# Gated convolution of a two-layer mixer block: projections as four blocks of two tiles, with both row halves under one high weight

## Chip, cores and metric

The kernel runs on one core of a Trainium2 chip. The metric is the device time of one execution in microseconds; three runs give 1208.83, 1209.06 and 1209.82, so the median is 1209.06 us.

## The reference

The reference is a chain of two networks of two layers each on 256 rows of width 1024, all in float32. The first network is a retention layer and a dilated-attention layer, each with a feed-forward part. The second is a "hybrid mixer" followed by an attention over a memory, twice; only the mixer matters here:

```python
proj = xn @ w_in
(gq, gk, gv, glr, ggate, cc, cb, ch, cgate,
 cq, ckv, kr, mgate) = jnp.split(proj, _split_points(), axis=-1)
...
u = cc * ch
conv = lax.conv_general_dilated(u, conv_w[:, None, :], window_strides=(1,), padding=[(CONV_K - 1, 0)], ...)
o_conv = cb * conv * jax.nn.silu(cgate)
...
return jnp.concatenate([o_gla, o_conv, o_mla], axis=-1) @ w_out
```

`cc`, `cb`, `ch` and `cgate` are four projections of 256 columns each. The gated linear attention gives `o_gla`, a latent attention with six heads gives `o_mla`.

## The kernel before

Every matrix product is made from three: an operand is held as a rounded high half and a low half (the remainder), and `high x high + high x low + low x high` is summed in PSUM. The weights come from HBM as one stream of chunks of up to 128 x 2048. For each chunk ScalarE rounds the high half (`split_hi`, L1491), VectorE subtracts it from the raw chunk for the low half (`split_lo`, L2069), and TensorE uses the chunk. There are three buffers: once TensorE has used chunk c, the two engines may split chunk c + 3. In their programs `passed()` waits until TensorE has used the next chunk, and `catch_up()` splits what has become free. Each engine executes its instructions in the order in which the code lists them, and waits on semaphores.

PSUM is cut into two accumulators `pair[:, 0]` and `pair[:, 1]`, each 128 x 2 x 512, which blocks of work take in turn, and four single banks `bank`. A block of TensorE may begin (`begin_block`) when what read the accumulator's earlier block has signalled `drained_a` (ScalarE) or `drained_v` (VectorE).

The four projections of the gated convolution are computed with the output columns on partitions: the weights are the stationary operand, the 256 rows of activations the moving one. Before, they are two calls of `features` per layer: each makes four tiles of 128 columns (`pairs(5, 7)` is both tiles of `cc` and `ch`, `pairs(6, 8)` both of `cb` and `cgate`) from two chunks. For every one of eight k rows and every tile there are three products of 256 columns (L650, L651, L652, in `product`).

Between the products TensorE takes turns `mla(g)` of the latent attention, after every second k row: for head g it transposes queries and keys (L1287), for head g - 1 it computes scores (L1297, L1298), for head g - 3 it transposes the probabilities (L1307), and every second turn it mixes values (L1323). ScalarE and VectorE have turns `mla(g)` of their own. VectorE's weighs the gates of head g - 2 by the reciprocal of the denominator (L2673, L2676) and takes the row maxima of head g - 1 (`softmax_max`, L2430 to L2434). ScalarE's copies the turned probabilities of head g - 3 (L1920), copies the turned queries and keys of head g (L1923), takes the exponentials of head g - 1 (L1928), and at odd g from 5 on copies a finished attention output (L1933). TensorE's scores of a head wait for the maxima of the head before, and its transposes of probabilities wait for the exponentials and for the copy of the head before.

The loop `for g in range(2, 10, 2)` in ScalarE's and VectorE's programs orders this: `mla(g)`, then extras (`gla_norm` and a split at g = 2, `gla_gate` at g = 4, `mix_out(0)` and a split at g = 8), then `passed()`, then the convolution's part, then `mla(g + 1)`, then at g = 2 and 4 a split. At g = 4 ScalarE copies `cc` out of PSUM (`c_c`, L1970) and VectorE multiplies it with `ch` (`c_u`, L2723). After the loop VectorE scales `cb` and `cgate` with the rows' reciprocal norms (`c_bg`, L2729), splits, and gates the attention outputs (L2697, L2702). GpSimd computes the reciprocal roots of the linear attention's norm (L521, L514), convolves `c_u` (L616 to L625) and multiplies with the gates (L629, L631), after which ScalarE and VectorE make the high and low half of the result (L1982, L2740) for the output projection, `to_model`. The last chunk of that projection is split on VectorE behind L2740.

The feed-forward part has another way to compute two tiles at a time, `up_tile`. The two halves of the activations stand side by side in `ahl`, so that one product of 512 columns multiplies the high weights with both halves; the low weights take one more product of 256 columns into the second half of the accumulator. The "cross" part, columns 256 to 511, is then copied out by ScalarE and added by VectorE. By default (`merged`) all low products come first (L762), then the high ones (L768). With `held`, a variant used at one place in each feed-forward part, low and high products alternate two and two (L749, L752).

Of the kernel before, what the change touches and what calls it, by code (L numbers as in the profile page):

```python
# [7 lines left out]
ALU = mybir.AluOpType  # L8
ACT = mybir.ActivationFunctionType
# [6 lines left out]
P = 128  # L16
SEQ = 256
# [4 lines left out]
RET_HEADS, RET_QK, RET_V = 4, 256, 512  # L22
# [48 lines left out]
def weight_blocks():  # L71

    r = np.arange
    blocks = []
    for h in range(RET_HEADS):
        blocks.append(("block", "ret_w_in", 0, np.concatenate([r(RET_QK) + h * RET_QK, r(RET_QK) + D + h * RET_QK]), r(KD)))
        blocks.append(("block", "ret_w_in", 0, r(RET_V) + 2 * D + h * RET_V, r(KD)))
        blocks.append(("block", "ret_w_in", 0, r(RET_V) + 4 * D + h * RET_V, r(KD)))  # L80
    blocks.append(("out", "ret_w_out", 0, r(D), r(RET_KT)))
    key_blocks = lambda l, heads: [("block", "mem_wk_2", l, np.concatenate([r(MEM_HD) + h * MEM_HD for h in heads]), r(KD))]
    blocks += key_blocks(0, SEAM_HEADS[0:1])

    def ffn(layer):
        for i in range(FF_TILES):
            cols = np.concatenate([r(P) + i * P + half * D_FF for half in range(2)])
            blocks.append(("block", "ffn_w_up", layer, cols, r(KD)))
            if i % 2 and i > 1:
                blocks.append(("out", "ffn_w_down", layer, r(D), r(2) + i - 3))  # L90
        blocks.append(("out", "ffn_w_down", layer, r(D), r(2) + 2 * (UPS - 1)))

    ffn(0)
    blocks += key_blocks(0, SEAM_HEADS[1:2])
    gw = ATT_HEADS * ATT_HD
    for b in range(PAIRS):
        at = lambda places: np.concatenate([r(ATT_HD) + g * gw + (2 * b + h) * ATT_HD for h, g in places])
        tiles = np.concatenate([at(PLACES), at(PLACES) + 2 * NG * gw]).reshape(ITEMS // 2, 2 * P)
        ups = [("block", "att_w", None, cols, r(KD)) for cols in tiles]
        values = [("block", "att_w", None, at(V_PLACES) + NG * gw, r(KD))]  # L100
        blocks += ups[:1] + values + ups[1:] if b == 0 else ups + values
    blocks.append(("out", "att_w_o", 0, r(D), r(KD)))
    blocks += key_blocks(0, SEAM_HEADS[2:3])
    ffn(1)
    part = lambda *ps: np.concatenate([r(CUT[p], CUT[p + 1]) for p in ps])
    pairs = lambda p, q: np.concatenate([r(P) + CUT[s] + u * P for u in range(2) for s in (p, q)])
    mem = r(MEM_H * MEM_HD)
    for l in range(DEPTH):
        blocks += key_blocks(l, r(MEM_H) if l else SEAM_HEADS[3:4])
        for cols in (part(9, 10), part(0, 1, 3), part(2)):  # L110
            blocks.append(("block", "w_in_2", l, cols, r(KD)))
        blocks.append(("block", "mla_w_uq_2", l, r(MLA_H * MQK), r(2)))
        blocks.append(("block", "mla_w_ukv_2", l, r(MLA_H * P), r(2)))
        for cols in (part(11, 12), part(4), pairs(5, 7), pairs(6, 8)):
            blocks.append(("block", "w_in_2", l, cols, r(KD)))
        blocks.append(("out", "w_out_2", l, r(D), np.array(MIX_TILES)))
        blocks.append(("block", "mem_wv_2", l, mem[0:2 * MEM_HD], r(KD)))
        blocks.append(("block", "mem_wq_2", l, mem, r(KD)))
        blocks.append(("block", "mem_wv_2", l, mem[2 * MEM_HD:], r(KD)))
        blocks.append(("out", "mem_wo_2", l, r(D), r(MEM_H)))  # L120
    return blocks
# [73 lines left out]
def hybrid_stack(nc, x_in, x_cols_in, wstream, cols_d, rows_in, gate_in, mem_in, mem_cols_in, pos_in, ident_d, ret_in, dil_in, sec_in, out):  # L195
# [5 lines left out]
    with ctx:  # L201
# [3 lines left out]
        def sem(name):  # L205
            return ctx.enter_context(nc.semaphore(name))
# [87 lines left out]
        m_gqk, m_gv = cut(1600, NT, 400), cut(2400, NT, GV)  # L294
        c_bg = cut(1600, 2, 2 * SEQ)
        c_b, c_g = c_bg[:, :, 0:SEQ], c_bg[:, :, SEQ:2 * SEQ]
        c_c, c_u, c_o = (cut(7776 + i * 512, 2, SEQ) for i in range(3))
        c_tap = cut(9312, SEQ)
        m_q, m_k = cut(3168, NT, MLA_H, MQK), cut(4320, NT, MLA_H, MQK)
        m_cn = cut(5728, NT, 2 * RANK)  # L300
# [75 lines left out]
        rope_ready, rope_sin, rope_tab = sem("rope_ready"), sem("rope_sin"), sem("rope_tab")  # L376
        pool_init = sem("pool_init")
        gla_pe, gla_act, gla_dve = sem("gla_pe"), sem("gla_act"), sem("gla_dve")
        conv_act, conv_pool, conv_hi = sem("conv_act"), sem("conv_pool"), sem("conv_hi")
        mem_hi, mem_lo = sem("mem_hi"), sem("mem_lo")  # L380
        keys_half = sem("keys_half")
        q_half, qh_out = sem("q_half"), sem("qh_out")
# [262 lines left out]
        def _(pe):  # L645
# [86 lines left out]
                            between.pop(0)()  # L732
                    w.chunk += 1

            def up_tile(held=None, between=(), merged=True, acts=(ahl, ahl)):

                p = begin_block("v")
                between = list(between)
# [3 lines left out]
                if held is not None:  # L742
# [12 lines left out]
                    mm.then_inc(chunk_used, 1)  # L755
                    w.chunk += 1
                    return
                if merged:
                    for k in range(KD):
                        for f in range(2):  # L760
                            sl = slice((2 * k + f) * P, (2 * k + f + 1) * P)
                            pe.matmul(pair[:, p, f, SEQ:2 * SEQ], wlo[:, slot, sl], acts[f][:, k, 0, :], start=k == 0, stop=False, skip_group_check=True)  # L762
                for k in range(KD):
                    for f in range(2):
                        both = acts[f][:, k, :, :].rearrange("p c s -> p (c s)")
                        sl = slice((2 * k + f) * P, (2 * k + f + 1) * P)
                        if merged:
                            mm = pe.matmul(pair[:, p, f, :], whi[:, slot, sl], both, start=False, stop=k == KD - 1, skip_group_check=True)  # L768
                        else:
                            mm = product(pair[:, p, f, 0:SEQ], whi[:, slot, sl], wlo[:, slot, sl], ahi[:, k, :], alo[:, k, :], k == 0, k == KD - 1)  # L770
                    if k == KD - 1:
                        mm.then_inc(chunk_used, 1)
                    if k % 2 and between:
                        between.pop(0)()
# [392 lines left out]
            for l in range(DEPTH):  # L1167
# [173 lines left out]
                gla_sums()  # L1341
                tokens("a", ahi, alo, between=[nothing, gla_turn, nothing, gla_scores])
                tokens("a", ahi, alo, between=[gla_states, nothing, lambda: (mla(0), gla_outputs(0)), lambda: (gla_outputs(1), mla(1))])
                features("v", ahi, alo, between=[lambda g=g: mla(g) for g in range(2, 6)])

                def gla_out():
                    pe.wait_ge(z_ready, RET_HEADS + l + 1)
                    turn(ocat, (0, 1), bank[:, 0, :])

                features("v", ahi, alo, between=[lambda: mla(6), lambda: mla(7), lambda: (mla(8), gla_out()), lambda: mla(9)])  # L1350

                def turn_gates(tiles, b):

# [114 lines left out]
        def _(act):  # L1468
# [354 lines left out]
            for l in range(DEPTH):  # L1823
# [138 lines left out]
                for g in range(2, 10, 2):  # L1962
                    mla(g)
                    if g == 8:
                        mix_out(0)
                        catch_up()
                    passed()
                    if g == 4:
                        p, n, _ = w.next_block("v")
                        act.activation(c_c, pair[:, p, :, 0:SEQ], ACT.Copy).then_inc(conv_act, 1)  # L1970
                    mla(g + 1)
                    if g < 6:
                        catch_up()
                p, n, _ = w.next_block("v")
                catch_up()
                mix_out(1)
                for a in range(MLA_PAIRS):
                    gated_out(a)
                act.wait_ge(drained_v[p], n)
                act.activation(c_g, c_g, ACT.Silu).then_inc(gate_ready, 1)  # L1980
                act.wait_ge(conv_pool, CONV_STEPS * (l + 1))
                act.activation(bhi[:, 3:5, :], c_o, ACT.Copy).then_inc(conv_hi, 1)  # L1982
# [77 lines left out]
        def _(dve):  # L2060
# [471 lines left out]
            for l in range(DEPTH):  # L2532
# [166 lines left out]
                def gated_out(a):  # L2699

                    dve.wait_ge(gated_hi, l * MLA_PAIRS + a + 1)
                    dve.tensor_tensor(blo[:, 5 + a, :], m_oT[a], bhi[:, 5 + a, :].bitcast(F32), ALU.subtract).then_inc(gated_lo, 1)  # L2702

                gcol = COLS["gla_norm_2"] + l * 3
                mix_tiles = (((0, 1), (gcol, gcol + 1)), ((2,), (gcol + 2,)))
                mla(1)
                for g in range(2, 10, 2):
                    mla(g)
                    if g == 2:
                        gla_norm()  # L2710
                        catch_up()
                    if g == 4:
                        gla_gate()
                    if g == 8:
                        mix_out(0)
                        catch_up()
                    passed()
                    if g != 4:
                        mla(g + 1)
                    if g == 4:  # L2720
                        p, n, _ = w.next_block("v")
                        dve.wait_ge(conv_act, l + 1)
                        dve.tensor_tensor(c_u, c_c, pair[:, p, :, SEQ:2 * SEQ], ALU.mult).then_inc(drained_v[p], 1)  # L2723
                        mla(g + 1)
                    if g < 6:
                        catch_up()
                p, n, _ = w.next_block("v")
                dve.wait_ge(spread_out, w.up("spread"))
                dve.tensor_tensor(c_bg.rearrange("p f (h s) -> p (f h) s", h=2), pair[:, p, :, :].rearrange("p f (h s) -> p (f h) s", h=2),  # L2729
                                  rstd_row[:, :].unsqueeze(1).to_broadcast([P, 4, SEQ]), ALU.mult).then_inc(drained_v[p], 1)  # L2730
                catch_up()
                gate_out(0)
                mix_out(1)
# [113 lines left out]
```

## Time and profile before

| | |
|---|---|
| median of three runs | 1209.06 us |
| the profiled execution | 1209.77 us, of which its span is 1208.0 us |
| TensorE busy | 1196.6 us, 99% |
| weight loads busy | 1061.2 us, 88% |
| VectorE busy | 862.9 us, 71% |
| ScalarE busy | 704.8 us, 58% |
| GpSimd busy | 146.6 us, 12% |
| granted TensorE clock | 0.999 of full speed over the span |

A busy share says how much of the span an engine had instructions in flight. Products of TensorE are pipelined, so that one that takes 0.28 us on the page may start 0.12 us after the one before it; the distance from start to start tells the pace. The chain of waits starts at the last instruction and goes back, at each step to what released it or to its forerunner on the same engine. It names one chain only.

### The profile page before, as it was taken

How to read it: one execution, taken by the hardware profiler on the slowest of the kernel's cores; microseconds unless marked ns; L12 is line 12 of the kernel's file. 1: busy time of each engine (PE TensorE's matmuls, PEld its weight loads, DVE VectorE, ACT ScalarE, POOL GpSimd, SP SyncE). 2: the span in 40 equal slices, each digit the busy share in tenths (PEclk: the TensorE clock that was granted, in tenths of full speed). 3: DMA queues.
4: the chain of work that ended last, by engine and by line, in shares of the span. 5: the costliest groups of instructions: out<-in, count | busy, mean ns of one | idle time of the engine just before them, and what ended most of it. 6: DMA issues, size and time to landing. Idle time of an engine off the chain costs nothing.

```text
span 1208.0 us, 19263 instructions
## 1 busy us (share of the span) xinstructions
PE 1196.6 (99%) x7614; PEld 1061.2 (88%) x7614; DVE 862.9 (71%) x1262; ACT 704.8 (58%) x1044; POOL 146.6 (12%) x185
## 2 busy tenths in 40 slices
PE   9999999999999999999999999999999999999997
PEld 8888888888888989999988888888899898999896
DVE  5566666876677898888887877677766567566665
ACT  6443345755566755555556765556676557566554
POOL 1000001200000100000000310430201511001500
PEclk9999999999999999999999999999999999999999
DMA  9644434755554644444444765654454453453331
GB/s 369 247 166 176 174 139 160 249 206 195 188 196 143 238 156 163 162 163 165 163 164 157 273 209 175 207 178 156 137 195 140 141 209 112 145 185 140 135 140 53
DMA packets 32711, 213.48 MB, mean 177 GB/s; under 512 B 3745, under 2 KB 4018, under 8 KB 11634
## 3 DMA queue, kind: packets, MB, share of 16 engines
q1 hardware_dynamic: 30546, 202.12, 48.0%
q0 software_dynamic: 1936, 9.90, 2.1%
q8 instruction: 60, 0.98, 0.3%
q10 hardware_dynamic: 144, 0.26, 0.1%
q14 instruction: 25, 0.20, 0.0%
HBM read 211.23 MB, written 1.05 MB: 176 GB/s over the span
## 4 chain that ended last, share of the span: by engine, by line
PE 97%; DVE 1%; ACT 1%; issue 1%; DMA 0%; POOL 0%; SPq 0%; ACTq 0%; DVEq 0%; POOLq 0%
PE pair L768 18%; PE pair L650 16%; PE pair L652 15%; PE pair L651 15%; PE pair L762 10%; PE bank L650 3%; PE bank L652 3%; PE bank L651 3%; PE bank L1059 1%; PE bank L886 1%; PE pair L752 1%; PE bank L1068 1%; PE bank L1081 1%; PE bank L1412 1%; PE bank L1391 1%
## 5 line engine op out<-in xcount | busy, mean ns | idle before, releaser
L2069 DVE TENSOR_TENSOR wlo<-raw,whi 128x2048 fp32r<-128x2048 f32 (+3 forms) x197 | 427.5, 2176 | 146.4 <-ACT whi L1491 145.6
L1491 ACT ACTIVATE whi<-raw 128x2048 fp32r<-128x2048 f32 (+3 forms) x197 | 358.2, 1821 | 169.5 <-PE pair L652 141.7
L768 PE MATMUL pair<-ahl,whi 128*128 128x512 f32 x832 | 208.8, 391 | 0.0
L768 PEld LDWEIGHTS pair<-ahl,whi 128*128 128x128 f32 x832 | 153.1, 188 | 29.5
L650 PE MATMUL pair<-whi,bhl 128*128 128x512 f32 (+3 forms) x416 | 150.7, 362 | 0.1
L652 PE MATMUL pair<-whi,bhl 128*128 128x512 f32 (+3 forms) x416 | 146.0, 351 | 0.0
L651 PE MATMUL pair<-wlo,bhl 128*128 128x512 f32 (+3 forms) x416 | 145.8, 351 | 0.0
L762 PE MATMUL pair<-ahl,wlo 128*128 128x256 f32 x832 | 115.2, 282 | 0.0
L762 PEld LDWEIGHTS pair<-ahl,wlo 128*128 128x128 f32 x832 | 110.6, 191 | 3.8
L650 PE MATMUL pair<-whi,ahl 128*128 128x512 f32 (+3 forms) x288 | 109.1, 379 | 0.9 <-DVE ahl L2097 0.9
L650 PE MATMUL pair<-ahl,whi 128*128 128x256 f32 x364 | 105.8, 291 | 0.5 <-issue 0.5
L652 PE MATMUL pair<-whi,ahl 128*128 128x512 f32 (+3 forms) x288 | 106.1, 368 | 0.0
L651 PE MATMUL pair<-wlo,ahl 128*128 128x512 f32 (+3 forms) x288 | 106.0, 368 | 0.0
L651 PE MATMUL pair<-ahl,whi 128*128 128x256 f32 x364 | 103.0, 283 | 0.0
L652 PE MATMUL pair<-ahl,wlo 128*128 128x256 f32 x364 | 103.0, 283 | 0.0
L650 PEld LDWEIGHTS pair<-whi,bhl 128*128 128x128 f32 x416 | 78.4, 188 | 9.6 <-issue 1.5
L652 PEld LDWEIGHTS pair<-whi,bhl 128*128 128x128 f32 x416 | 78.3, 188 | 7.6
L651 PEld LDWEIGHTS pair<-wlo,bhl 128*128 128x128 f32 x416 | 78.4, 189 | 7.4 <-issue 0.2
L650 PEld LDWEIGHTS pair<-ahl,whi 128*128 128x128 f32 x364 | 69.9, 192 | 1.9 <-issue 1.3
L651 PEld LDWEIGHTS pair<-ahl,whi 128*128 128x128 f32 x364 | 69.9, 192 | 0.2
L652 PEld LDWEIGHTS pair<-ahl,wlo 128*128 128x128 f32 x364 | 69.8, 192 | 0.0
L650 PE MATMUL bank<-whi,bhl 128*128 128x512 f32 x176 | 68.8, 391 | 0.0
(340 smaller groups left out, 1959.9 us busy)
## 6 DMA issues: line engine op xcount, KB each, us to landing
raw<-wstream_d SPq DMA_DIRECT2D x159, 1024.0 KB, 4.8
raw<-wstream_d SPq DMA_DIRECT2D x26, 768.0 KB, 4.3
arena<-mem_cols_d POOLq DMA_DIRECT2D x5, 1024.0 KB, 6.6
raw<-wstream_d SPq DMA_DIRECT2D x4, 832.0 KB, 5.8
raw<-wstream_d SPq DMA_DIRECT2D x4, 800.0 KB, 4.6
raw<-wstream_d SPq DMA_DIRECT2D x6, 512.0 KB, 3.8
gain_row<-rows_d POOLq DMA_DIRECT2D x5, 512.0 KB, 3.9
raw<-wstream_d SPq DMA_DIRECT2D x2, 576.0 KB, 3.4
```

The lines of the kernel that those rows point to most:

```text
L650: pe.matmul(out_ap, lhi, rhi, start=first, stop=False, skip_group_check=True)
L651: pe.matmul(out_ap, lhi, rlo, start=False, stop=False, skip_group_check=True)
L652: return pe.matmul(out_ap, llo, rhi, start=False, stop=last, skip_group_check=True)
L752: mm = pe.matmul(pair[:, p, f, :], whi[:, slot, sl], both, start=False, stop=k == KD - 1, skip_group_check=True)
L762: pe.matmul(pair[:, p, f, SEQ:2 * SEQ], wlo[:, slot, sl], acts[f][:, k, 0, :], start=k == 0, stop=False, skip_group_check=True)
L768: mm = pe.matmul(pair[:, p, f, :], whi[:, slot, sl], both, start=False, stop=k == KD - 1, skip_group_check=True)
L886: mm = pe.transpose(bank[:, k // 2, (k % 2 * NT + t) * P:(k % 2 * NT + t + 1) * P], x[:, t, k * P:(k + 1) * P], ident[:, :])
L1059: mm = pe.matmul(to, keys_queries[rows, 3 + i // 2, own], keys_queries[rows, i // 2, keys], start=True, stop=True)
L1068: mm = pe.transpose(bank[:, 2 * h + qt, s:s + P], d_p[h][:, qt * DIL_W + s:qt * DIL_W + s + P], ident[:, :])
L1081: pe.matmul(out_t[h].rearrange("p (q c) -> p q c", q=NT), v[:, kt, h * ATT_HD:(h + 1) * ATT_HD], pt[h][:, :, 2 * kt * P:(2 * kt + 1) * P], ...
L1491: act.activation(whi[:, n % RING, 0:width[n]], raw[:, n % RAW, 0:width[n]], ACT.Copy).then_inc(hi_ready, 1)
L2069: dve.tensor_tensor(wlo[:, n % RING, 0:width[n]], raw[:, n % RAW, 0:width[n]], whi[:, n % RING, 0:width[n]].bitcast(F32), ALU.subtract).th ...
```

## The change

The stream's order of columns changes so that each layer has four blocks of two tiles: tile u of `cc` with tile u of `ch` for u = 0, 1, then tile u of `cb` with tile u of `cgate`. The chunks are as many and as large as before. Each block is a call of `up_tile` with the new option `alternating`: per k row the two low products, then the two high ones of 512 columns. The turns `mla(2)` to `mla(9)` of TensorE stay where they were, after every second half block of k rows.

ScalarE copies the cross part of each of the four blocks, right after `passed()` in the loop (`c_cross`). VectorE gets `conv_sum` at the same place: it adds the cross part to the main part (`c_sum`), then for the first two blocks multiplies `cc` with `ch` into half of `c_u`, and for the other two scales `cb` and `cgate` into half of `c_bg`. The copy of `cc`, the one product `c_u` and the one scaling of 1024 columns go. A new semaphore `conv_gated` tells ScalarE when both scalings are done.

```diff
-    pairs = lambda p, q: np.concatenate([r(P) + CUT[s] + u * P for u in range(2) for s in (p, q)])
+    both = lambda p, q, u: np.concatenate([r(P) + CUT[s] + u * P for s in (p, q)])
...
-        for cols in (part(11, 12), part(4), pairs(5, 7), pairs(6, 8)):
+        for cols in (part(11, 12), part(4), both(5, 7, 0), both(5, 7, 1), both(6, 8, 0), both(6, 8, 1)):
...
-        c_c, c_u, c_o = (cut(7776 + i * 512, 2, SEQ) for i in range(3))
+        c_u, c_o = (cut(8288 + i * 512, 2, SEQ) for i in range(2))
+        c_cross, c_sum = [cut(at, 2, SEQ) for at in (7776, 12256)], cut(11744, 2, SEQ)
...
-            def up_tile(held=None, between=(), merged=True, acts=(ahl, ahl)):
+            def up_tile(held=None, between=(), merged=True, acts=(ahl, ahl), alternating=False):
...
-                if merged:
+
+                def low_weights(k):
+
+                    for f in range(2):
+                        sl = slice((2 * k + f) * P, (2 * k + f + 1) * P)
+                        pe.matmul(pair[:, p, f, SEQ:2 * SEQ], wlo[:, slot, sl], acts[f][:, k, 0, :], start=k == 0, stop=False, skip_group_check=True)
+
+                if merged and not alternating:
                     for k in range(KD):
-                        for f in range(2):
-                            sl = slice((2 * k + f) * P, (2 * k + f + 1) * P)
-                            pe.matmul(pair[:, p, f, SEQ:2 * SEQ], wlo[:, slot, sl], acts[f][:, k, 0, :], start=k == 0, stop=False, skip_group_check=True)
+                        low_weights(k)
                 for k in range(KD):
+                    if alternating:
+                        low_weights(k)
                     for f in range(2):
...
-                features("v", ahi, alo, between=[lambda g=g: mla(g) for g in range(2, 6)])
+                up_tile(alternating=True, between=[nothing, lambda: mla(2), nothing, lambda: mla(3)])
+                up_tile(alternating=True, between=[nothing, lambda: mla(4), nothing, lambda: mla(5)])
...
-                features("v", ahi, alo, between=[lambda: mla(6), lambda: mla(7), lambda: (mla(8), gla_out()), lambda: mla(9)])
+                up_tile(alternating=True, between=[nothing, lambda: mla(6), nothing, lambda: mla(7)])
+                up_tile(alternating=True, between=[nothing, lambda: (mla(8), gla_out()), nothing, lambda: mla(9)])
...
-                    if g == 4:
-                        p, n, _ = w.next_block("v")
-                        act.activation(c_c, pair[:, p, :, 0:SEQ], ACT.Copy).then_inc(conv_act, 1)
+                    p, _, _ = w.next_block("v")
+                    act.activation(c_cross[(g // 2 + 1) % 2], pair[:, p, :, SEQ:2 * SEQ], ACT.Copy).then_inc(cross_out, 1)
                     mla(g + 1)
...
-                act.wait_ge(drained_v[p], n)
+                act.wait_ge(conv_gated, 2 * (l + 1))
                 act.activation(c_g, c_g, ACT.Silu).then_inc(gate_ready, 1)
...
+                def conv_sum(u, gates):
+
+                    p, n, _ = w.next_block("v")
+                    if u == 0 and not gates:
+                        dve.wait_ge(gla_dve, gd + 12)
+                        dve.wait_ge(var_ready, RET_HEADS + l + 1)
+                    dve.wait_ge(cross_out, w.up("cross"))
+                    dve.tensor_tensor(c_sum, pair[:, p, :, 0:SEQ], c_cross[u], ALU.add).then_inc(drained_v[p], 1)
+                    dve.wait_ge(drained_v[p], n)
+                    if gates:
+                        if u == 0:
+                            dve.wait_ge(spread_out, w.up("spread"))
+                        dve.tensor_tensor(c_bg[:, u, :].rearrange("p (h s) -> p h s", h=2), c_sum,
+                                          rstd_row[:, :].unsqueeze(1).to_broadcast([P, 2, SEQ]), ALU.mult).then_inc(conv_gated, 1)
+                    else:
+                        step(dve.tensor_tensor(c_u[:, u, :], c_sum[:, 0, :], c_sum[:, 1, :], ALU.mult))
...
                     passed()
-                    if g != 4:
-                        mla(g + 1)
-                    if g == 4:
-                        p, n, _ = w.next_block("v")
-                        dve.wait_ge(conv_act, l + 1)
-                        dve.tensor_tensor(c_u, c_c, pair[:, p, :, SEQ:2 * SEQ], ALU.mult).then_inc(drained_v[p], 1)
-                        mla(g + 1)
+                    conv_sum((g // 2 + 1) % 2, g > 4)
+                    mla(g + 1)
                     if g < 6:
                         catch_up()
-                p, n, _ = w.next_block("v")
-                dve.wait_ge(spread_out, w.up("spread"))
-                dve.tensor_tensor(c_bg.rearrange("p f (h s) -> p (f h) s", h=2), pair[:, p, :, :].rearrange("p f (h s) -> p (f h) s", h=2),
-                                  rstd_row[:, :].unsqueeze(1).to_broadcast([P, 4, SEQ]), ALU.mult).then_inc(drained_v[p], 1)
                 catch_up()
                 gate_out(0)
```

## Rows read from the trace of the kernel before

**Rows 1.** The page: busy time by engine, and the chain of waits by engine.
```profile
PE 1196.6 (99%) x7614; PEld 1061.2 (88%) x7614; DVE 862.9 (71%) x1262; ACT 704.8 (58%) x1044; POOL 146.6 (12%) x185
...
PE 97%; DVE 1%; ACT 1%; issue 1%; DMA 0%; POOL 0%; SPq 0%; ACTq 0%; DVEq 0%; POOLq 0%
```

**Rows 2.** Timeline, TensorE (start us, us, engine, line, operation, out<-in, [idle before]).
```profile
919.94 0.36 PE L650 MATMUL pair<-ahl,whi 128*128 128x256 f32 x1
...
922.90 0.39 PE L1297 MATMUL bank<-arena 96*128 96x128 f32 x2
```

**Rows 3.** Timeline, VectorE, first layer.
```profile
926.52 2.28 DVE L2069 TENSOR_TENSOR wlo<-raw,whi 128x2048 fp32r<-128x2048 f32 x1
...
929.94 0.17 DVE L2434 TENSOR_SCALAR stat<-stat 128x2 f32<-128x2 f32 x1
...
936.37 0.17 DVE L2434 TENSOR_SCALAR stat<-stat 128x2 f32<-128x2 f32 x1
...
938.37 0.68 DVE L2723 TENSOR_TENSOR arena<-arena,pair 128x512 f32<-128x512 f32 x1
938.97 0.16 DVE L2673 RECIPROCAL stat<-stat 128x2 f32<-128x2 f32 x1
...
940.17 0.17 DVE L2434 TENSOR_SCALAR stat<-stat 128x2 f32<-128x2 f32 x1
...
947.14 0.26 DVE L2434 TENSOR_SCALAR stat<-stat 128x2 f32<-128x2 f32 x1
948.50 0.17 DVE L2673 RECIPROCAL stat<-stat 128x2 f32<-128x2 f32 x1 [1.11 <-ACT arena L1928]
```

**Rows 4.** Timeline, ScalarE, the same stretch.
```profile
927.46 0.49 ACT L1920 ACTIVATE arena<-bank 128x384 f32<-128x384 f32 x1 [1.59 <-PE bank L1307]
...
931.04 1.90 ACT L1491 ACTIVATE whi<-raw 128x2048 fp32r<-128x2048 f32 x1
...
937.46 0.58 ACT L1970 ACTIVATE arena<-pair 128x512 f32<-128x512 f32 x1
937.94 0.47 ACT L1920 ACTIVATE arena<-bank 128x384 f32<-128x384 f32 x1
...
948.32 0.47 ACT L1920 ACTIVATE arena<-bank 128x384 f32<-128x384 f32 x1
```

**Rows 5.** Timeline, TensorE: scores of head 4, transposes of head 5 (both layers).
```profile
936.74 0.39 PE L1297 MATMUL bank<-arena 96*128 96x128 f32 x2
...
948.85 0.55 PE L1307 MATMUL bank<-ident,arena 128*128 128x128 f32 x3
...
1128.94 0.55 PE L1307 MATMUL bank<-ident,arena 128*128 128x128 f32 x3
```

**Rows 6.** Timeline, TensorE: a block of `up_tile` in the alternating order (`held`).
```profile
211.27 0.40 PE L749 MATMUL pair<-ahl,wlo 128*128 128x256 f32 x2
...
214.06 0.40 PE L749 MATMUL pair<-ahl,wlo 128*128 128x256 f32 x2
```

**Rows 7.** Groups by line with shapes kept apart, VectorE (busy us, mean ns | idle before).
```profile
L2352 DVE TENSOR_TENSOR arena<-arena 128x256 f32<-128x256 f32 x42 | 17.4, 415 | 0.0
```

**Rows 8.** Timeline, VectorE and TensorE: scaling, last splits, last chunk of the projection.
```profile
954.75 1.22 DVE L2729 TENSOR_TENSOR arena<-pair,rstd_row 128x1024 f32<-128x1024 f32 x1
...
968.58 4.48 DVE L2069 TENSOR_TENSOR wlo<-raw,whi 128x2048 fp32r<-128x2048 f32 x2
...
971.00 0.47 PE L650 MATMUL pair<-whi,bhl 128*128 128x512 f32 x1
...
1147.96 4.48 DVE L2069 TENSOR_TENSOR wlo<-raw,whi 128x2048 fp32r<-128x2048 f32 x2
```

**Rows 9.** Timeline, GpSimd, and VectorE's instruction beside its second row.
```profile
928.94 1.64 POOL L514 TENSOR_TENSOR stat<-stat 128x8 f32<-128x8 f32 x1
...
965.66 2.43 POOL L563 TENSOR_TENSOR tables<-tables,arena 128x1024 f32<-128x1024 f32 x1
...
965.73 2.93 DVE L2740 TENSOR_TENSOR bhl<-arena,bhl 128x512 fp32r<-128x512 f32 x1 [4.92 <-ACT bhl L1982]
```

More of the change, by code:

```diff
@@ L378, in hybrid_stack @@
         gla_pe, gla_act, gla_dve = sem("gla_pe"), sem("gla_act"), sem("gla_dve")
-        conv_act, conv_pool, conv_hi = sem("conv_act"), sem("conv_pool"), sem("conv_hi")
+        conv_gated, conv_pool, conv_hi = sem("conv_gated"), sem("conv_pool"), sem("conv_hi")
         mem_hi, mem_lo = sem("mem_hi"), sem("mem_lo")
@@ L2717, in _ @@
                     passed()
-                    if g != 4:
-                        mla(g + 1)
-                    if g == 4:
-                        p, n, _ = w.next_block("v")
-                        dve.wait_ge(conv_act, l + 1)
-                        dve.tensor_tensor(c_u, c_c, pair[:, p, :, SEQ:2 * SEQ], ALU.mult).then_inc(drained_v[p], 1)
-                        mla(g + 1)
+                    conv_sum((g // 2 + 1) % 2, g > 4)
+                    mla(g + 1)
                     if g < 6:
                         catch_up()
-                p, n, _ = w.next_block("v")
-                dve.wait_ge(spread_out, w.up("spread"))
-                dve.tensor_tensor(c_bg.rearrange("p f (h s) -> p (f h) s", h=2), pair[:, p, :, :].rearrange("p f (h s) -> p (f h) s", h=2),
-                                  rstd_row[:, :].unsqueeze(1).to_broadcast([P, 4, SEQ]), ALU.mult).then_inc(drained_v[p], 1)
                 catch_up()
```

## Prediction

> **What bounds the kernel now.** I read the chain of waits first: 97% of the span lies on TensorE [rows 1]. That says which engine to cost, but it shows one chain only. If another engine arrives just before TensorE would have waited, it leaves no trace there. So I then read the stretch that the change touches, engine by engine in order of time: in the first of the two layers from 919.94, the first product of the gated convolution, to 953.43, the first product of the output projection. Three things are to be seen.
>
> *TensorE has almost no holes.* A half block with 24 products of 256 columns (two k rows, four tiles, three products) takes 2.96 us [rows 2], about 0.12 us a product with 0.08 lost at the switch. After each comes a turn `mla(g)` of the latent attention: transposes, scores and mixing for heads in flight.
>
> *VectorE and ScalarE run one serial chain through the same stretch, with nothing left over.* Follow it [rows 3, 4]: VectorE splits a chunk (926.52), weighs head 1 and takes the row maxima of head 2 (the last piece at 929.94); ScalarE takes its exponentials and starts the next chunk's high half directly after (931.04); VectorE waits for that half, splits and does head 3 (936.37), then `gla_gate` and the product `c_u` (938.37), then head 4 (940.17); ScalarE takes exponentials, copies an attention output and makes another high half; VectorE splits, head 5 (947.14); ScalarE takes the exponentials of head 5, then copies the turned probabilities of head 4 (948.32). From 926.52 to 948.79 each link follows the one before it within some 0.05 us: 929.94 + 0.17 = 930.11 and the exponentials end just ahead of 931.04; 936.37 + 0.17, 938.37, 940.17 are neighbours in VectorE's queue.
>
> *TensorE meets that chain at two tight places* [rows 5]. The scores of head 4 start at 936.74, the maxima of head 3 are there at 936.37 + 0.17 = 936.54: slack 0.1 to 0.2 us. The transposes of head 5 start at 948.85, and the copy of head 4 ends at 948.32 + 0.47 = 948.79: slack zero. Both chains are critical here, and only one has a name on the page.
>
> The second layer repeats this 180.09 us later (1128.94 against 948.85) [rows 5].
>
> **The change part by part.**
>
> *TensorE's products.* Each pair of a k row and a tile had three products of 256 columns, 3 x 0.120 = 0.360 us. It gets one of 256 (low weights) and one of 512 (high weights on both halves). This alternating order of two and two already runs in this kernel: four k rows between 211.27 and 214.06, so 0.6975 us for a k row of two tiles, 0.349 per pair [rows 6]. The saving is 0.011 us per pair. A half block with eight pairs falls from 2.96 to 4 x 0.6975 + 0.08 = 2.87, by 0.09 us; eight half blocks a layer and two layers make 1.4 us. That is the whole of what TensorE gains if its pace follows the columns. If it followed the loads instead, 128 of them would go, each worth 1061.2 / 7614 = 0.139 us of load time [rows 1]: 18 us. But at 0.12 us from product to product [rows 2], a load each, the loads overlap one another, and with a third fewer of them a k row falls only from 0.72 to 0.70 us [rows 6]. I take 1.4. The chunks, their bytes and the places of the `mla` turns stay as they were.
>
> The Trainium skill, page "Perfetto Trace Analysis", section "Identifying the Most-Contended Engine", judges TensorE's headroom by the busy share of its weight loads, not by that of its products; it is 88% here [rows 1], and by that rule 128 loads fewer should tell.
>
> *VectorE, blocks 1 and 2 (g = 2 and 4).* Each gets a sum of 512 columns from PSUM and then a product of 256. Both exist as forms: `c_u`, with one operand in PSUM, takes 0.68 us [rows 3], the product of 256 columns 0.415 [rows 7]. The product waits for the sum, and `step` waits for the product, so I add 0.03 us for each of two waits: 0.68 + 0.03 + 0.41 + 0.03 = 1.15 us. In block 1 nothing was there before: +1.15. In block 2 it takes the place of `c_u`, which cost 0.60 (938.37 to the next start, 938.97): +0.55. Both sit ahead of `mla(g+1)` in VectorE's queue; behind them wait the weighing and the maxima, for which ScalarE waits with its exponentials and, behind those, the chunk's high half, for which VectorE waits again. Without the waits, by the spacing of back-to-back starts (0.60 and 0.33), they would be +0.93 and +0.33.
>
> *ScalarE's copies of the cross halves.* Each 512 columns, 0.58 us, next start 0.48 later [rows 4]. In block 1 ScalarE idles (1.59 us ahead of 927.46); in block 2 the new copy stands where `c_c` was copied; in block 4 it idles again until the mixing. In block 3 the copy stands between the exponentials of head 5 and the copy of head 4, which is on the chain: +0.48.
>
> *Blocks 3 and 4 on VectorE.* Block 3's sum and scaling fall behind the maxima of head 5, where VectorE waits 1.11 us ahead of 948.50 [rows 3]; with that cover gone they cost up to 1.4 us on the way to a split that TensorE needs a block later. Block 4's are 0.71 + 0.68 = 1.39 in place of 1.22 (the scaling of 1024 columns at 954.75) [rows 8]: +0.17, ahead of the gating of the attention outputs. Buffers come free in time: each block is read out two blocks ahead of its reuse, and the last sum frees its buffer earlier than the scaling did.
>
> *The sum, first layer.* The chain starts from the scores of head 1, which come 0.09 earlier.
> - Maxima of head 3: 936.54 + 1.15 - 0.09 = 937.60. TensorE, four half blocks faster, would be there at 936.38; it waits to about 937.66, a stall of 1.28. Its shift against before is now +0.92.
> - Copy of head 4: 948.79 + 1.15 + 0.55 + 0.48 - 0.09 = 950.88. TensorE would be there at 948.85 + 0.92 - 3 x 0.09 = 949.50, and starts at 950.94: a stall of 1.44, shift +2.09. One more half block: **+2.00**.
> - Behind it, the gating of the outputs ends in a split that TensorE waits for at 971.00 [rows 8]: 968.58 + 4.48 / 2 = 970.82, and the product after it takes 0.47 us, as after a wait. That chain hangs on the same copy and on the +0.17: +2.09 + 0.17 = **+2.26** for the layer.
>
> In the second layer that split starts at 1147.96 and is done at 1150.20, while the product, 180.09 us after 971.00, comes at 1151.09 [rows 5, 8]; the 0.17 is covered: **+2.00**.
>
> Together +4.26. On the profiled execution (1209.77 us, of which 1208.0 are the span) it gives 1214.0; the median of the runs, 1209.06, lies 0.7 lower, so **1213.3 us**.
>
> By the bounds: with the cheap ends (0.93 + 0.33 + 0.48 - 0.18 = 1.56 a layer) +3.1, or 1212.2.
>
> *GpSimd beside the new product.* In block 1 the product (two SBUF inputs, about 929.4) falls into GpSimd's power of eight values, 928.94 to 930.58 [rows 9]. Does it wait? Elsewhere it would: the subtraction at 965.73 took 2.93 us, ending after a GpSimd product that began at 965.66 and ran 2.43, where `c_u` with as many columns took 0.68. But the small operation at 929.94 took its 0.17 in the middle of the power, and the one at 947.14, beside a GpSimd scaling, took 0.26. So I cost it at nothing; if it waits until 930.58, it costs 1.2 a layer, +2.4, or 1215.7.
>
> The Trainium skill ("SBUF — State Buffer", section "Who interferes with whom") says that a VectorE instruction with two SBUF inputs and a GpSimd one that reads SBUF exclude each other for the whole instruction. The 2.93 us agree with it; by it the sum would be the dear one, near 1215.7.
>
> **The rivals.**
> 1. *TensorE's gain alone* (not slower): the chain's links would have to hide the new work. That decides if the maxima of head 3 can move 1.15 us later without TensorE noticing. Gain 1.4: 1207.7. Against it: the slack at 936.74 is 0.2 and at 948.85 zero.
> 2. *Only part lands*: the link from maxima to exponentials to high half is looser than it looks, because ScalarE's high half need not follow the exponentials if those come late; then only block 2 and the copy count, 0.55 + 0.48 - 0.18 = 0.85 a layer: +1.7, 1210.8. Against it: the order in ScalarE's queue is fixed.
> 3. *More than the chain*: the product in block 1 waits for GpSimd in part or whole, or block 3's sum, late as it is, pushes the splits: +1.2 to +2.4 on top, 1214.5 to 1215.7. Against it: [rows 3], the 0.17 at 929.94.
> 4. *Weight loads set TensorE's pace, and the chain has room too*: up to 18 us less, 1191. Against it: [rows 2, 6] for the first, [rows 5] for the second.
>
> **How the numbers follow.** Forecast 0.62; rival 1 0.11; rival 2 0.10; rival 3 0.14; rival 4 0.03. What a measurement of this kernel can tell from no change is about 0.2%, 2.4 us. Slower: the forecast and rival 3, and a little of rival 2's upper end, 0.79; same: rival 1 and most of rival 2, 0.18; faster: rival 4, 0.03. The range leaves out rivals 1 and 4 and the far end of rival 3: 1210.5 to 1215.8.
>
> **What the changed profile would show.** Right: holes of 1.2 to 1.5 us in TensorE ahead of the scores of head 4 and the transposes of head 5, in both layers, ended by VectorE's maxima and by ScalarE's copy of head 4; half blocks of 2.87 us; the copy of the cross half in block 3 between exponentials and that copy. Wrong: TensorE without holes from 919.94 on (rival 1); a product in block 1 of over 0.6 us (rival 3); half blocks far from 2.87 (rival 4, or an order that costs).

## The result and the profile after

The changed kernel takes 1214.09 us (1213.73 to 1214.50, six runs) against 1209.03 (1208.83 to 1209.86, six runs): ratio 1.0039, 95% interval 1.0029 to 1.0049. It is slower by 5.06 us (by the interval 3.5 to 5.9); 1213.3 was forecast. The profiled execution took 1213.80 us, its span 1212.0.

The page of the changed kernel, busy time by engine and the chain of waits by engine, to be laid beside [rows 1]:

```profile
PE 1195.7 (99%) x7486; PEld 1051.4 (87%) x7486; DVE 870.1 (72%) x1274; ACT 708.6 (58%) x1050; POOL 146.3 (12%) x185
...
PE 89%; DVE 4%; ACT 3%; issue 2%; DMA 1%; POOL 0%; SPq 0%; DVEq 0%; ACTq 0%; POOLq 0%
```

TensorE has 128 products fewer and is busy 0.9 us less. That alone does not show a gain, since its busy time also differs between the variants below that have the same products (1193.8 in e5, 1197.0 in e3); the pace further down does. Its share of the chain of waits falls from 97% to 89%, and those of VectorE and ScalarE rise from 1% each to 4% and 3%. What TensorE waited for, over the whole span (engine and line, waited for: us in total, times, longest):

```profile
PE bank L1315 <- ACT arena L1930: 2.3, 2, 1.1
PE bank L1305 <- DVE stat L2442: 2.0, 2, 1.0
```

Neither row exists for the kernel before. L1315 is the transposing of probabilities (L1307 before), L1930 ScalarE's copy of the turned probabilities (L1920), L1305 the scores (L1297), L2442 the scaling of the row maxima (L2434). Two waits, once in each layer, at the two places of [rows 5]: 4.3 us in all.

TensorE in the first layer, in order of time (the convolution's first product is at 919.31 here):

```profile
923.20 0.48 PE L764 MATMUL pair<-ahl,wlo 128*128 128x256 f32 x2
...
926.08 0.49 PE L1315 MATMUL bank<-ident,arena 128*128 128x128 f32 x3
...
937.05 0.49 PE L1305 MATMUL bank<-arena 96*128 96x128 f32 x2 [1.00 <-DVE stat L2442]
...
950.40 0.55 PE L1315 MATMUL bank<-ident,arena 128*128 128x128 f32 x3 [1.15 <-ACT arena L1930]
...
1132.93 0.55 PE L1315 MATMUL bank<-ident,arena 128*128 128x128 f32 x3 [1.15 <-ACT arena L1930]
```

A half block takes 926.08 - 923.20 = 2.88 us, against 2.96 in [rows 2]; this is TensorE's gain. The scores of head 4 wait 1.00 us for the maxima of head 3, the transposes of head 5 wait 1.15 for a copy. The figure in brackets counts from the modelled end of the product before; counted from where the next product would have started, the holes are about 1.2 and 1.3 (935.50 + 0.38 and 946.21 + 2.88 are those places, by the spacings of the same steps elsewhere).

VectorE, then ScalarE and GpSimd, in the same stretch; they answer to [rows 3, 4, 9]:

```profile
928.01 0.68 DVE L2719 TENSOR_TENSOR arena<-pair,arena 128x512 f32<-128x512 f32 x1
928.73 0.42 DVE L2727 TENSOR_TENSOR arena<-arena 128x256 f32<-128x256 f32 x1
929.19 0.17 DVE L2681 RECIPROCAL stat<-stat 128x2 f32<-128x2 f32 x1
...
936.83 0.17 DVE L2442 TENSOR_SCALAR stat<-stat 128x2 f32<-128x2 f32 x1
...
938.84 0.68 DVE L2719 TENSOR_TENSOR arena<-pair,arena 128x512 f32<-128x512 f32 x1
...
940.01 0.17 DVE L2681 RECIPROCAL stat<-stat 128x2 f32<-128x2 f32 x1
...
950.07 0.69 DVE L2719 TENSOR_TENSOR arena<-pair,arena 128x512 f32<-128x512 f32 x1 [1.60 <-ACT arena L1979]
```
```profile
949.40 0.57 ACT L1979 ACTIVATE arena<-pair 128x512 f32<-128x512 f32 x1
949.87 0.47 ACT L1930 ACTIVATE arena<-bank 128x384 f32<-128x384 f32 x1
```
```profile
928.23 1.65 POOL L515 TENSOR_TENSOR stat<-stat 128x8 f32<-128x8 f32 x1
```

Block 1's sum and product put the weighing of head 1 off by 929.19 - 928.01 = 1.18 us. Block 2's take 940.01 - 938.84 = 1.17, in place of the 0.60 of `c_u`. ScalarE's copy of block 3 puts the copy for which TensorE waits off by 0.47. GpSimd's power of eight values ran beside block 1's product, which still took 0.42 us.

### The profile page after: what moved, and what is told of

Its sections match the earlier page's. It is cut to its first block, busy times and chain, and to the rows that moved or that the text cites. A ratio compares the mean times of both kernels' runs of the same rounds, so it can differ in the third digit from the quotient of the medians.

```text
span 1212.0 us, 19031 instructions
## 1 busy us (share of the span) xinstructions
PE 1195.7 (99%) x7486; PEld 1051.4 (87%) x7486; DVE 870.1 (72%) x1274; ACT 708.6 (58%) x1050; POOL 146.3 (12%) x185
## 4 chain that ended last, share of the span: by engine, by line
PE 89%; DVE 4%; ACT 3%; issue 2%; DMA 1%; POOL 0%; SPq 0%; DVEq 0%; ACTq 0%; POOLq 0%
PE pair L776 19%; PE pair L651 13%; PE pair L653 13%; PE pair L652 13%; PE pair L764 10%; PE bank L651 3%; PE bank L653 3%; PE bank L652 3%; DMA raw<-wstream_d 1%; ACT whi L1501 1%; PE bank L1067 1%; PE bank L894 1%; PE pair L753 1%; PE bank L1076 1%; PE bank L1089 1%
## 5 line engine op out<-in xcount | busy, mean ns | idle before, releaser
L776 PE MATMUL pair<-ahl,whi 128*128 128x512 f32 x960 | 249.0, 392 | 0.0
L776 PEld LDWEIGHTS pair<-ahl,whi 128*128 128x128 f32 x960 | 172.6, 188 | 29.5
L764 PE MATMUL pair<-ahl,wlo 128*128 128x256 f32 x960 | 142.0, 284 | 0.0
L764 PEld LDWEIGHTS pair<-ahl,wlo 128*128 128x128 f32 x960 | 133.6, 191 | 8.2
L651 PE MATMUL bank<-whi,bhl 128*128 128x512 f32 x176 | 68.8, 391 | 0.0
L651 PE MATMUL pair<-ahl,whi 128*128 128x256 f32 x236 | 68.0, 288 | 0.5 <-issue 0.5
L652 PE MATMUL bank<-wlo,bhl 128*128 128x512 f32 x176 | 68.5, 389 | 0.0
L653 PE MATMUL bank<-whi,bhl 128*128 128x512 f32 x176 | 68.5, 389 | 0.0
L653 PE MATMUL pair<-ahl,wlo 128*128 128x256 f32 x236 | 66.8, 283 | 0.0
L652 PE MATMUL pair<-ahl,whi 128*128 128x256 f32 x236 | 66.8, 283 | 0.0
L651 PEld LDWEIGHTS pair<-whi,ahl 128*128 128x128 f32 x288 | 54.1, 188 | 9.5 <-issue 1.8
```

The source lines that it names most:

```text
L651: pe.matmul(out_ap, lhi, rhi, start=first, stop=False, skip_group_check=True)
L652: pe.matmul(out_ap, lhi, rlo, start=False, stop=False, skip_group_check=True)
L653: return pe.matmul(out_ap, llo, rhi, start=False, stop=last, skip_group_check=True)
```

## The experiments

Theory 1: the loss is one serial chain of VectorE and ScalarE, which ended level with TensorE before and is now longer by 1.18 + 0.57 + 0.47 us in each layer. Theory 2: the loss lies with TensorE's new products, or with the added work as such. The table has TensorE's times from the convolution's first product on, each the start of one row of a timeline less the start of that first product, and the times of the runs. The first product starts, from the table's top to its bottom, at 919.94, 919.31, 919.95, 919.20, 919.88, 918.87, 919.31 and 919.99.

| kernel | scores of head 4 | transposes of head 5 | the projection's last chunk | transposes of head 5, second layer | median us | ratio to before, 95% |
|---|---|---|---|---|---|---|
| before | 16.80 | 28.91 | 51.06 | 209.00 | 1209.03 | 1 |
| after | 17.74 | 31.09 | 53.45 | 213.62 | 1214.09 | 1.0039 (1.0029 to 1.0049) |
| e1, both behind | 16.65 | 28.51 | 50.80 | 208.31 | 1209.16 | 0.9995 (0.9986 to 1.0004) |
| e2, VectorE's behind | 16.65 | 28.89 | 51.23 | 209.10 | 1209.29 | 0.9999 (0.9990 to 1.0009) |
| e3, copy behind | 17.74 | 30.59 | 53.17 | 212.89 | 1213.87 | 1.0034 (1.0021 to 1.0048) |
| e4, before, loaded | 17.82 | 30.08 | 52.23 | 211.34 | 1211.83 | 1.0019 (1.0009 to 1.0028) |
| e5, chain shortened | 16.49 | 28.25 | no wait | 207.51 | 1207.93 | 0.9989 (0.9980 to 0.9998) |
| e6, block 1 behind | 16.65 | 29.98 | 52.34 | 211.39 | 1212.09 | 1.0020 (1.0011 to 1.0030) |

The kernel before, beside which each ran, took 1209.59 us for e1 to e4 and 1209.24 for e5 and e6; a ratio is to these. The changed kernel was measured beside the 1209.03 of the first row.

**e1: the new work behind the attention's turns.** VectorE's `conv_sum` goes behind `mla(g + 1)`, ScalarE's copy in block 3 too.

```diff
-                    conv_sum((g // 2 + 1) % 2, g > 4)
                     mla(g + 1)
+                    conv_sum((g // 2 + 1) % 2, g > 4)
...
+                    if g == 6:
+                        mla(g + 1)
                     act.activation(c_cross[(g // 2 + 1) % 2], pair[:, p, :, SEQ:2 * SEQ], ACT.Copy).then_inc(cross_out, 1)
-                    mla(g + 1)
+                    if g != 6:
+                        mla(g + 1)
...
-                pool.wait_ge(max_ready, mla_at(l) + 5)
+                pool.wait_ge(conv_made, 2 * (l + 1))
...
```

Left out are the lines by which the products signal `conv_made`, and a wait that keeps block 4's sum behind block 3's scaling.

> The changed kernel with three steps moved in their queues: VectorE's sum and product (and scaling) of a block stand behind the attention turn mla(g+1) instead of ahead of it, and in block 3 ScalarE's copy of the cross half stands behind its turn, too. GpSimd then waits for the products themselves (a new semaphore). TensorE's products are as in the changed kernel. Theory 1 (the loss is the serial chain of VectorE and ScalarE, lengthened by 1.18 + 0.57 + 0.47 us a layer): all three leave the chain, and c_u's old 0.60 us with them; TensorE's stalls of 1.0 to 1.2 us ahead of the scores of head 4 and the transposes of head 5 go, and about 1.1 us of its own gain of 1.4 shows against the kernel before: 1207.9 us (1207.0 to 1208.8). Theory 2 (the loss comes with TensorE's new products or with the added work as such, wherever it stands): 1213 to 1214.

VectorE now does the sum where it used to wait for ScalarE's high half, and TensorE's rows at the two places have no wait:

```profile
929.98 0.69 DVE L2724 TENSOR_TENSOR arena<-pair,arena 128x512 f32<-128x512 f32 x1
930.71 0.43 DVE L2732 TENSOR_TENSOR arena<-arena 128x256 f32<-128x256 f32 x1
932.97 2.29 DVE L2080 TENSOR_TENSOR wlo<-raw,whi 128x2048 fp32r<-128x2048 f32 x1 [1.84 <-ACT whi L1501]
```
```profile
936.60 0.49 PE L1305 MATMUL bank<-arena 96*128 96x128 f32 x2
...
948.46 0.49 PE L1315 MATMUL bank<-ident,arena 128*128 128x128 f32 x3
```

The same operations, the same products on TensorE, other places in two queues: the 5 us are gone. Theory 2 falls. The size was missed, and 1209.16 lies outside the range: 1.1 us under the kernel before were expected; the trace has 0.7 from the first product to the end (287.35 against 288.06), the medians 0.4, with an interval that holds zero. Two small waits were left: the scores of head 4 still come 0.16 later than in e5, and the projection's last chunk still waits for its split. What they are worth is asked in e5.

**e2: only VectorE's part behind.** As e1 without the lines of ScalarE.

> As the first, but only VectorE's sums, products and scalings move behind mla(g+1); ScalarE's copy of block 3 stays between the exponentials of head 5 and the copy of head 4. Theory 1: the chain has lost 0.60 us (the old c_u) and gained 0.47 against the kernel before, so the transposes of head 5 come about 0.15 us earlier than there, and 0.1 us more is gained behind them: 1208.6 us (1208.0 to 1209.6). Theory 2: 1213 to 1214.

1209.29, within what was expected. But the transposes of head 5 come as late as before, not 0.15 earlier. The rows between show where the difference went: VectorE's weighing of gates and scaling of the maxima, in the turn that takes the maxima of head 5, first in the kernel before, then in e2.

```profile
945.86 0.69 DVE L2676 TENSOR_SCALAR arena<-arena,stat 128x64 f32<-128x64 f32 x2
```
```profile
944.59 0.44 DVE L2684 TENSOR_SCALAR arena<-arena,stat 128x64 f32<-128x64 f32 x2
...
945.62 0.54 DVE L2442 TENSOR_SCALAR stat<-stat 128x2 f32<-128x2 f32 x1
```

The scaling took 0.26 in [rows 3], so it loses 0.28 us; the weighing ahead of it gains 0.25. GpSimd's convolution starts at another time relative to VectorE, now that it waits for the products, and holds up another of its instructions (see the last section); on the chain the two all but cancel. Counted from each trace's first product, the maxima of head 4 come 0.61 us earlier than before (19.62 against 20.23), the split behind them 0.53 (22.99 against 23.52), and the maxima of head 5 end 0.50 earlier (26.96 against 27.46); the copy then takes 0.48. Most of what was missed is the 0.08 us that the split lost; why it did, no run tells.

**e3: only ScalarE's copy behind.** The changed kernel with ScalarE's lines of e1 alone.

> The changed kernel with ScalarE's copy of block 3 alone moved behind its turn mla(7); VectorE's queue as in the changed kernel. Theory 1: the stall ahead of the scores of head 4 stays at 1.0 us, the one ahead of the transposes of head 5 shrinks by the copy's 0.47 us in each layer: -0.9 us, 1213.1 us. Theory 2: no difference, 1214.0.

```profile
937.62 0.49 PE L1305 MATMUL bank<-arena 96*128 96x128 f32 x2 [1.00 <-DVE stat L2445]
...
950.47 0.55 PE L1315 MATMUL bank<-ident,arena 128*128 128x128 f32 x3 [0.66 <-ACT arena L1930]
```

The first wait stays at 1.00 us, the second falls from 1.15 to 0.66, by the copy's size: the transposes of head 5 come 0.50 us earlier in the first layer. But only 0.28 of it are left at the projection's last chunk. VectorE shows why:

```profile
951.27 0.69 DVE L2722 TENSOR_TENSOR arena<-pair,arena 128x512 f32<-128x512 f32 x1 [2.25 <-ACT arena L1981]
952.00 1.02 DVE L2727 TENSOR_TENSOR arena<-arena,rstd_row 128x512 f32<-128x512 f32 x1
...
954.28 2.41 DVE L2080 TENSOR_TENSOR wlo<-raw,whi 128x2048 fp32r<-128x2048 f32 x1
```

Block 3's sum waits 0.65 us longer for the copy than in the changed kernel (2.25 against 1.60), and starts 0.63 later (31.39 against 30.76 us after the first product). The scaling behind it takes 1.02 where it took 0.69, and the next split no longer waits for ScalarE's high half: it starts when VectorE is done, and the gating of the attention outputs stands behind it. So the copy moved off one path and onto the next. The size was missed: 0.9 us less than the changed kernel was expected. From the first product to the end the trace has 0.5 less (292.22 against 292.69), the median 0.2, and the interval of the ratio overlaps with that of the changed kernel; the times do not decide between the theories here, the rows do.

**e4: the kernel before, with idle work at block 1's place.** Two products on scratch memory of VectorE, 512 and 256 columns.

```diff
                     passed()
+                    if g == 2:
+                        load = [cut(at, 512) for at in (11744, 12256)]
+                        dve.wait_ge(gla_dve, gd + 12)
+                        dve.wait_ge(var_ready, RET_HEADS + l + 1)
+                        step(dve.tensor_tensor(load[1], load[0], load[0], ALU.mult))
+                        step(dve.tensor_tensor(load[1][:, 0:SEQ], load[0][:, 0:SEQ], load[0][:, 0:SEQ], ALU.mult))
                     if g != 4:
                         mla(g + 1)
```

> The kernel before, its products and blocks unchanged, with two idle products added on VectorE (512 and 256 columns on scratch, about 0.69 + 0.42 us with their waits, 1.17 us together) at the place where the changed kernel has block 1's sum and product. Theory 1: TensorE stalls by about 1.0 us ahead of the scores of head 4, and the transposes of head 5 come 1.1 us later, in both layers: +2.2 us, 1211.3 us, though TensorE's work is untouched. Theory 2 (TensorE's new products): 1209.0, as before. A theory of slack (the chain is looser than its rows look): below 1210.

```profile
927.65 0.69 DVE L2722 TENSOR_TENSOR arena<-arena 128x512 f32<-128x512 f32 x1
928.37 0.43 DVE L2723 TENSOR_TENSOR arena<-arena 128x256 f32<-128x256 f32 x1
```
```profile
936.69 0.49 PE L1297 MATMUL bank<-arena 96*128 96x128 f32 x2 [0.85 <-DVE stat L2434]
```

1.18 us of work that nobody reads, on an engine that is busy 71% of the span: the transposes of head 5 come 30.08 - 28.91 = 1.17 us later in the first layer and 2.34 later in the second, and the runs are 2.2 us longer (1211.83 against 1209.59 beside them). The two waits in the edit cost nothing in this trace: the first row shows no idle time. At the scores of head 4 the chain had 0.16 us of slack: of 1.18 us, 17.82 - 16.80 = 1.02 arrive there; at the transposes of head 5 it had none.

**e6: block 1's sum alone behind.** The changed kernel, with `mla(g + 1)` ahead of `conv_sum` for g = 2.

> The changed kernel with VectorE's sum and product of block 1 alone moved behind its turn mla(3); blocks 2 to 4 and ScalarE's copies as in the changed kernel. Theory 1: the chain loses 1.18 us in each layer; the stall ahead of the scores of head 4 goes, and the one ahead of the transposes of head 5 stays, with about 0.57 + 0.47 us on the chain against the kernel before: 2.3 us less than the changed kernel, 1211.7 us (1211.0 to 1212.4). Theory 2 (no single chain; the stalls have separate causes, and only the first one goes): 2.0 us less at the first stall, given back at the second: 1213.5.

```profile
936.64 0.49 PE L1305 MATMUL bank<-arena 96*128 96x128 f32 x2
...
949.97 0.55 PE L1315 MATMUL bank<-ident,arena 128*128 128x128 f32 x3 [1.13 <-ACT arena L1930]
```

1212.09 lies in the range that was expected. The first wait is gone, the second is as long as in the changed kernel, since TensorE arrives earlier by what it no longer waits; but it ends 31.09 - 29.98 = 1.11 us earlier. What is left against the kernel before, 29.98 - 28.91 = 1.07 us, is near the 0.57 + 0.47 of the other two links. The length of a wait says little, the time at which it ends says what the chain costs. One chain is read at two places; these are not two causes.

**e5: the chain shortened.** From e1, two splits are moved. VectorE's split at the end of g = 2 goes behind the maxima of head 3; the split of the projection's last chunk goes ahead of the wait for GpSimd, on ScalarE and VectorE.

```diff
                     mla(g)
+                    if g == 4:
+                        catch_up()
...
                     conv_sum((g // 2 + 1) % 2, g > 4)
-                    if g < 6:
+                    if g == 4:
                         catch_up()
...
+                split_lo(w.chunk)
                 dve.wait_ge(conv_hi, l + 1)
...
+                split_hi(w.chunk)
                 act.wait_ge(conv_pool, CONV_STEPS * (l + 1))
```

> The kernel with sums and copy moved behind the turns, and two splits moved as well: VectorE's split at the end of g = 2 stands behind the maxima of head 3 (it waited there for ScalarE's high half, ahead of the maxima for which TensorE waits), and the split of the projection's last chunk, on ScalarE and VectorE, stands ahead of the wait for GpSimd's convolution. Theory 1 (what bounds this stretch is the order in VectorE's and ScalarE's queues): the last small wait ahead of the scores of head 4 (0.17 us) goes, and in the first layer the wait of 0.2 us for the projection's last chunk; TensorE's eight half blocks, 0.08 us faster each, show in full. 0.75 us a layer and 0.2 more in the first: 1207.3 us (1206.8 to 1208.2). Theory 2 (the rest of the gain is lost in TensorE or elsewhere): as with the moved sums alone, 0.4 us under the kernel before, 1208.6.

```profile
935.80 0.39 PE L1305 MATMUL bank<-arena 96*128 96x128 f32 x2
...
947.56 0.49 PE L1315 MATMUL bank<-ident,arena 128*128 128x128 f32 x3
```

Neither row has a wait. The median is 1207.93 us, 1.3 under the kernel before that ran beside it (0.9989, interval 0.9980 to 0.9998); from the first product to the end the trace has 286.58 against 288.06, 1.5 us less. 0.75 us a layer and 0.2 more had been expected, 1.7 in all. It beats both kernels, the one before by an interval that just leaves out 1, and by about TensorE's own gain of eight half blocks and two layers at 0.08 us, 1.3 us. The kernel before with the same two splits moved was not run, so what they alone would give there is not known.

## Why the prediction was right

The forecast was +4.26 us; the medians give +5.06, and the two traces, from the convolution's first product to the end, 292.69 - 288.06 = +4.63. Step by step:

- **TensorE's gain**: 0.09 us a half block was forecast, 0.08 came (2.96 to 2.88). The pace followed the columns, which stay the same, and not the number of loads: a half block has 8 loads fewer of 24, and takes 0.08 us less, so rival 4 fell.
- **The chain's links**: block 1 at 1.15, measured 1.18; block 2 at +0.55, measured +0.57; the copy at +0.48, measured 0.47; the chain's earlier start at -0.09, measured -0.08 (VectorE's split starts 6.50 us after the first product instead of 6.58).
- **The shifts**: scores of head 4 +0.92, measured 17.74 - 16.80 = 0.94; transposes of head 5 +2.09, measured 2.18; the projection's last chunk +2.26, measured 2.39. The second layer +2.09 at the transposes, measured 213.62 - 209.00 - 2.39 = 2.23. All missed to the same side, by 0.02 to 0.14; in part since the waits of 0.03 us were a little short (0.04 measured) and the chain started 0.01 later than was taken.
- **The price of GpSimd beside block 1's product**: costed at nothing, and nothing it was: 0.42 us in the middle of the power (928.23 to 929.88).
- **The cover of block 3**: costed at nothing. In the changed kernel that held; in e3, where the sum came 0.63 us later, it no longer did.
- **The rivals**: TensorE's gain alone was not what came, since [rows 5] had said the slack truly, and e4 measured it. That only a part of the links counts fell with e4 and e6: block 1's sum is worth its full 1.1 to 1.2 us a layer. Nothing more than the chain came (rival 3): the product in block 1 did not wait for GpSimd.

What the traces leave open is 0.4 us between their +4.63 and the medians' +5.06. Both lie in the interval of 3.5 to 5.9 us, and so does the forecast. One execution's start varies by more than what is missing: the first product, before which the change touches nothing that TensorE does, comes 0.63 us earlier in the changed kernel's trace, and anywhere from 918.87 to 919.99 in the eight. The first wait of TensorE for a split chunk, at the kernel's start, was 1.2 us before, 1.1 after, and up to 2.3 in other profiled runs. Which part of the 0.4 is that, was not told apart.

## What to carry to other kernels

Where one engine is busy 99% of the time and the chain of waits shows it alone, look at what ends just before it starts: list, for each wait of that engine, when the thing waited for was ready, and follow the other engines' queues between two such places. If they run without a gap from one to the next, as here, a microsecond added there costs a microsecond (1.18 us cost 1.17 in e4), though the engine is idle 29% of the span. New work then belongs behind the links of that chain, into the waits which its own engines have (here 2.9 and 3.1 us on VectorE, ahead of ScalarE's high halves), even though it becomes ready earlier. What waits for the moved work is then next to look at: in e3 nearly half of the gain was lost there.

## What the runs showed of the hardware

GpSimd and VectorE held each other up at operations of very different size, and the start decided who waited. In the kernel before, a sum of GpSimd began 0.49 us after VectorE's split of 943.46 and took 2.38 us:

```profile
943.95 2.38 POOL L625 TENSOR_TENSOR arena<-arena 128x255 f32<-128x255 f32 x1
```

The same sum takes 0.73 us in e1, where it begins after the split. There it is VectorE's scaling of two values, 0.17 us in a quiet place, that meets the sum, begun 0.22 us earlier:

```profile
946.14 0.73 POOL L626 TENSOR_TENSOR arena<-arena 128x255 f32<-128x255 f32 x1
...
946.36 0.54 DVE L2445 TENSOR_SCALAR stat<-stat 128x2 f32<-128x2 f32 x1
```

It ended at 946.90, 0.03 us after GpSimd's. These 0.28 us more than in [rows 3] lay on the chain, but so did the 0.25 us by which the weighing of gates was longer in the kernel before, beside the sum of 2.38 us; a later start of GpSimd moved the loss from one instruction to another. GpSimd's power of eight values, on the other hand, slowed nothing beside it: 0.17 us at 929.94 in the kernel before [rows 3, 9], 0.42 at 928.73 after. It could be held up itself: in e4 it began 0.22 us after the idle product of 512 columns and took 1.96 us instead of 1.64. The Trainium skill ("SBUF — State Buffer", section "Who interferes with whom") says of VectorE's two-port modes that the instruction issued first, VectorE's or GpSimd's, gets the shared ports for its whole duration, and the other waits. The 0.54 us agree with that, the power of 1.65 us does not: VectorE's instructions beside it, though they began later, did not wait.
